# The first mixer's values of k tile 0, multiplied at the start of the kernel

**Profiler page.** One profiled execution on the slowest core, in us unless ns is written; L12 is line 12 of the kernel. 1 busy time (PEld: TensorE's weight loads), 2 busy tenths in 40 slices (PEclk: granted clock), 3 DMA queues, 4 the chain that ended last, 5 costly groups with the idle time before them and its releaser, 6 DMA issues.

```text
span 158.0 us, 2327 instructions; the slowest of 8 cores (155.8 to 158.0 us)
## 1 busy us (share of the span) xinstructions
PE 146.7 (93%) x884; PEld 102.9 (65%) x884; DVE 80.9 (51%) x148; ACT 65.8 (42%) x100; POOL 42.8 (27%) x37
## 2 busy tenths in 40 slices
PE   6997869999999999999999999999999999999930
PEld 4476558888888868873477676685764544475720
DVE  0067458648756654973015033409375963672083
ACT  3315264164256069012147229357399623245000
POOL 6504230340332030000040604707999500000000
PEclk9999968999999999999999999999999999999995
DMA  5999999999999999999968999999999999400002
GB/s 44 246 319 299 329 350 324 313 360 325 351 304 326 255 315 329 318 337 304 292 262 268 296 304 287 304 325 319 329 350 350 326 323 323 109 0 4 0 0 68
DMA packets 12672, 41.80 MB, mean 265 GB/s; under 512 B 1586, under 2 KB 2098, under 8 KB 12660
## 3 DMA queue, kind: packets, MB, share of 16 engines
q1 hardware_dynamic: 11876, 40.39, 80.4%
q10 hardware_dynamic: 784, 1.26, 3.3%
HBM read 41.34 MB, written 0.30 MB: 264 GB/s over the span
## 4 chain that ended last, share of the span: by engine, by line
PE 82%; DMA 8%; DVE 4%; SPq 3%; issue 1%; ACT 1%; DVEq 0%; ACTq 0%
PE ps L900 19%; PE ps L946 9%; DMA tb<-in_stream 8%; PE ps L863 8%; PE ps L896 7%; PE ps L865 7%; PE ps L864 7%; PE ps L1092 5%; PE ps L1038 4%; PE ps L1197 4%; PE ps L1055 2%; PE ps L998 2%; SPq L396 2%; PE ps L1069 1%; PE ps L1004 1%; DVE tb L662 1%
## 5 line engine op out<-in xcount | busy, mean ns | idle before, releaser
L464 POOL TENSOR_TENSOR h_lo<-h_full,h_hi 128x512 fp32r<-128x512 f32 x8 | 12.2, 1530 | 40.4 <-ACT h_full L569 40.4
L652 DVE TENSOR_TENSOR raw_lo<-raw,w_hi 128x1024 fp32r<-128x1024 f32 x9 | 11.8, 1308 | 15.8 <-ACT w_hi L501 15.8
L476 POOL TENSOR_TENSOR c_bc<-raw,c_bc 128x1024 f32<-128x1024 f32 x7 | 17.0, 2427 | 8.2 <-ACT raw L553 7.8
L946 PE MATMUL ps<-raw,ho 128*64 128x512 f32 x64 | 15.2, 602 | 0.0
L745 DVE CUSTOM_DVE_ANT_0 lg<-ps,tb 128x512 f32<-128x512 f32 x12 | 8.2, 689 | 13.3 <-PE ps L998 6.2
L515 ACT ACTIVATE lg<-lg,small 128x512 f32<-128x512 f32 x12 | 8.7, 721 | 13.8 <-DVE small L745 13.7
L501 ACT ACTIVATE w_hi<-raw 128x1024 fp32r<-128x1024 f32 x11 | 11.6, 1056 | 4.9 <-DMA raw<-in_stream 4.9
L900 PE MATMUL ps<-h_hi,w_hi 128*128 128x512 f32 x48 | 13.5, 420 | 0.0
L863 PE MATMUL ps<-w_hi,h_hi 128*128 128x512 f32 x32 | 13.2, 414 | 0.0
L900 PE MATMUL ps<-h_lo,w_hi 128*128 128x512 f32 x48 | 13.2, 393 | 0.0
L865 PE MATMUL ps<-w_hi,h_lo 128*128 128x512 f32 x32 | 12.5, 392 | 0.0
(11 more groups left out here) (177 smaller groups left out, 275.1 us busy)
## 6 DMA issues: line engine op xcount, KB each, us to landing
raw<-in_stream SPq DMA_DIRECT2D x66, 512.0 KB, 15.5
tb<-in_stream SPq DMA_DIRECT2D x4, 512.0 KB, 11.9
before_kt<-in_stream SPq DMA_DIRECT2D x3, 512.0 KB, 8.0
tb<-bias_rows ACTq DMA_DIRECT2D x4, 272.0 KB, 9.9
raw<-in_xlast SPq DMA_DIRECT2D x1, 512.0 KB, 16.4
before_kt<-in_stream SPq DMA_DIRECT2D x1, 256.0 KB, 9.7
tb<-in_xres SPq DMA_DIRECT2D x1, 256.0 KB, 9.7
tb<-in_ln_g SPq DMA_DIRECT2D x2, 128.0 KB, 7.6
```

The lines of the kernel that those rows point to most:

```text
L464: nc.gpsimd.tensor_tensor(hlv[:, k, :], h_full[:, SEQ * (k % 2):SEQ * (k % 2) + SEQ], hhv[:, k, :].bitcast(F32), ALU.subtract).then_inc(hl ...
L476: nc.gpsimd.tensor_tensor(gacc[:, :], slot(PLACE["gate", m]), gacc[:, :], ALU.add).then_inc(gate_used, 1)
L652: nc.vector.tensor_tensor(part(1, n), src, part(0, n).bitcast(F32), ALU.subtract).then_inc(lo_dve, 1)
L946: ins = mm(bank(b)[OWN * half:OWN * half + OWN, :], HO[:, k, :], piece[:, 512 * half:512 * half + 512], start=k == 0, stop=k == KT - 1)
```

**Timings so far.**

- time, median of 3 runs: 160.51 us (160.15 to 161.59)
- the profiled execution's own time: 159.79 us
- its span, slowest core: 158.0 us (the cores: 155.8 to 158.0)
- TensorE busy: 146.7 us, 93%
- VectorE, ScalarE, GpSimd busy: 80.9, 65.8 and 42.8 us
- moved by DMA: 41.80 MB, mean 265 GB/s

**Task.**

```python
def hybrid_layer(x, c, w_in, w_out, ...):                 # x (1, 512, 1024), c (1, 1024)
    shift, scl, gate = jnp.split(c @ w_ada + b_ada, 3, axis=-1)
    h = x * (1 + scl[:, None]) + shift[:, None]
    qa, ka, va, za, qb, kvb, gb, zb = jnp.split(h @ w_in, IN_OFFSETS, axis=-1)
    o_a = dilated_attention(qa, ka, va, ...)              # first mixer, 8 heads of 64
    k_c, v_c, k_s, v_s, k_w, v_w = split(kvb)             # second mixer: 2 groups of 64
    o_b = nsa_attention(qb, compress(k_c), compress(v_c), k_s, v_s, k_w, v_w, sigmoid(gb), ...)
    y = jnp.concatenate([o_a * jax.nn.silu(za), o_b * jax.nn.silu(zb)], axis=-1) @ w_out
    return layer_norm(ALPHA * x + (1 + gate[:, None]) * y, ln_g, ln_b)
```

**Modification.** The weights of the values of k tile 0 take the second half of the rows of piece ("x", 0), whose first half is k tile 0 of x; before, that piece was 256 KB. The other values' weights move up by one k tile, and the piece ("va", 1) is now the one of 256 KB. For k tiles 0 and 1 the piece of x comes ahead of "p1", and "asc" of k tile 1 comes earlier. The twelve matmuls of k tile 0 of the values run at the start, mixed with those of the first phase, in banks 4 to 7; ScalarE and VectorE copy their sums to a new tile vp, and the four sums are added when the values are copied out: two by VectorE in the same instruction, two by GpSimd afterwards. To make room for vp the ring has 14 slots. c is loaded on ScalarE's queue, in two rows on different partitions; VectorE takes over one of the two copies of c_bc and no longer waits for the constants. Eight warm-up matmuls wait for the reductions of k tile 0 and the landing of x.

```diff
-NRAW = 16
+NRAW = 14
-WARM = 3, 9
+WARM = 3, 6, 2, 2, 3
...
-    STREAM += [("ash", 0), ("asc", 0), ("p1", 0), ("x", 0)] if not _k else [("ash", _k), ("p1", _k)]
-    if _k % 2:
-        STREAM += [("x", (_k + 1) // 2)]
-    if _k:
-        STREAM += [("asc", _k)]
+    if _k == 0:
+        STREAM += [("ash", 0), ("asc", 0), ("x", 0), ("p1", 0)]
+    elif _k == 1:
+        STREAM += [("ash", 1), ("asc", 1), ("x", 1), ("p1", 1)]
+    else:
+        STREAM += [("ash", _k), ("p1", _k)] + [("x", (_k + 1) // 2)] * (_k % 2) + [("asc", _k)]
...
-    STREAM += [("va", _m), ("w1", 2 * _m), ("w1", 2 * _m + 1)] + [("gate", g) for g in ((), (0, 1), (2, 3, 4), (5, 6, 7))[_m]]
+    STREAM += [("va", _m + 1), ("w1", 2 * _m), ("w1", 2 * _m + 1)]
+    STREAM += [("gate", g) for g in ((), (0, 1), (2, 3, 4), (5, 6, 7))[_m]]
...
+VA_ROUNDS = {0: (1,), 2: (2, 3), 4: (4, 5), 6: (6, 7)}
...
 def lo_on_pool(n):
-    return n in VA[1:3]
+    return n in VA[2:4]
...
         @block.sync
-            sp.dma_start(c_row.rearrange("p (a b) -> p a b", a=16), crow.rearrange("(a b) -> a b", a=16)[None])\
-                .then_inc(c_in, 16)
...
         @block.gpsimd
-            split_lo(VA[1])
+            split_lo(VA[2])
...
-            split_lo(VA[2])
+            split_lo(VA[3])
...
-            for m in range(3, KT):
+            for m in range(3, KT - 1):
                 gate_sums(m)
+            for t in range(2):
+                pool.wait_ge(va_act, t + 1)
+                nc.gpsimd.tensor_tensor(va[:, t, :], va[:, t, :], vp[:, SEQ * t:SEQ * t + SEQ], ALU.add)\
+                    .then_inc(va_pool, 1)
+            gate_sums(KT - 1)
...
         @block.scalar
+            for half in range(2):
+                act.dma_start(c_rows[half].rearrange("p (a b) -> p a b", a=16),
+                              crow[SEQ * half:SEQ * half + SEQ].rearrange("(a b) -> a b", a=16)[None]).then_inc(c_in, 16)
...
             for k in range(KT):
-                split_hi(k)
+                if k >= 2:
+                    split_hi(P1[k])
...
                 scaled(h_full[:, SEQ * (k % 2):SEQ * (k % 2) + SEQ], src, k).then_inc(hf_set, 1)
+                if k < 2:
+                    split_hi(P1[k])
+                if k == 0:
+                    for t in range(2):
+                        act.wait_ge(vp_done, t + 1)
+                        nc.scalar.activation(vp[:, SEQ * t:SEQ * t + SEQ], bank(4 + t), ACT.Copy).then_inc(vp_act, 1)
...
         @block.vector
-            dve.wait_ge(small_in, 32)
+            dve.wait_ge(small_in, 16)
...
             for k in range(KT):
                 ada(k, 0)
-                if k:
-                    split_lo(k)
+                if k >= 2:
+                    split_lo(P1[k])
                 ada(k, 1)
                 if k == 0:
-                    split_lo(k)
+                    f = split_cols(VA[0])
+                    src = landed(dve, SPLIT[VA[0]])
+                    nc.vector.tensor_copy(part(0, VA[0])[:, f], src[:, f]).then_inc(v0_hi, 1)
+                    split_lo(VA[0])
                     dve.wait_ge(row_mm, 1)
                     nc.vector.tensor_copy(trow, ps[0:16, 0:TROW]).then_inc(row_set, 1)
+                if k < 2:
+                    split_lo(P1[k])
+                if k == 0:
+                    for t in range(2, NT):
+                        dve.wait_ge(vp_done, t + 1)
+                        nc.vector.tensor_copy(vp[:, SEQ * t:SEQ * t + SEQ], bank(4 + t)).then_inc(vp_dve, 1)
...
-                        nc.vector.tensor_copy(va[:, t, :], bank(VA_BANK[t])).then_inc(va_dve, 1)
+                        nc.vector.tensor_tensor(va[:, t, :], bank(VA_BANK[t]), vp[:, SEQ * t:SEQ * t + SEQ], ALU.add)\
+                            .then_inc(va_dve, 1)
...
         @block.tensor
+            pe.wait_ge(ada_set, 1)
+            warm_up(WARM[2])
+            pe.wait_ge(ada_set, 2)
+            warm_up(WARM[3])
+            landed(pe, ("x", 0))
+            warm_up(WARM[4])
...
+            def early_values(which_w, which_h):
+
+                hi_wait(pe, VA[0])
+                pe.wait_ge(hh_set, 1)
+                if which_w:
+                    lo_wait(pe, VA[0])
+                if which_h:
+                    pe.wait_ge(hl_set, 1)
+                w, h = part(which_w, VA[0])[:, split_cols(VA[0])], (hhv, hlv)[which_h]
+                for t in range(NT):
+                    ins = mm(bank(4 + t), h[:, 0, P * t:P * t + P], w, start=not which_w and not which_h,
+                             stop=which_h == 1, skip_group_check=True)
+                    if which_h:
+                        ins.then_inc(vp_done, 1)
+
+            early_values(0, 0)
+            early_values(1, 0)
+            main(0, 0, 0, P1_BANKS[4:])
+            early_values(0, 1)
+            main(0, 1, 0, P1_BANKS[4:]).then_inc(w_used, 1)
+            main(0, 0, 1, P1_BANKS[4:])
+            for which_w, which_h in ((0, 0), (1, 0), (0, 1)):
+                ins = main(0, which_w, which_h, P1_BANKS[:4])
+            ins.then_inc(w_used, 1)
+            for k in range(1, KT - 1):
                 for which_w, which_h in ((0, 0), (1, 0), (0, 1)):
...
+                    ins = main(k, which_w, which_h, P1_BANKS)
                 ins.then_inc(w_used, 1)
...
                 if i < 8 and i % 2 == 0:
-                    project_va(i)
+                    project_va(VA_ROUNDS[i][0])
                     turn(i - 2)
-                    project_va(i + 1)
+                    for j in VA_ROUNDS[i][1:]:
+                        project_va(j)
```

More of the change, by code:

```diff
@@ L69 @@
 for _k in range(KT):
-    STREAM += [("ash", 0), ("asc", 0), ("p1", 0), ("x", 0)] if not _k else [("ash", _k), ("p1", _k)]
-    if _k % 2:
-        STREAM += [("x", (_k + 1) // 2)]
-    if _k:
-        STREAM += [("asc", _k)]
+    if _k == 0:
[4 more added lines that the diff above has]
+        STREAM += [("ash", _k), ("p1", _k)] + [("x", (_k + 1) // 2)] * (_k % 2) + [("asc", _k)]
 STREAM += [("ka", m) for m in range(2)] + [("q", k) for k in range(KT)]
 for _m in range(4):
-    STREAM += [("va", _m), ("w1", 2 * _m), ("w1", 2 * _m + 1)] + [("gate", g) for g in ((), (0, 1), (2, 3, 4), (5, 6, 7))[_m]]
+    STREAM += [("va", _m + 1), ("w1", 2 * _m), ("w1", 2 * _m + 1)]
+    STREAM += [("gate", g) for g in ((), (0, 1), (2, 3, 4), (5, 6, 7))[_m]]
 STREAM += [("z", k) for k in range(KT)] + [("wo", r) for r in range(KT)]
 PLACE = {u: n for n, u in enumerate(STREAM)}
-SPLIT = [u for u in STREAM if u[0] in ("p1", "ka", "va")]
+SPLIT = [u for u in STREAM if u[0] in ("p1", "ka", "va") or u == ("x", 0)]
 SPLIT_NO = {u: n for n, u in enumerate(SPLIT)}
-KA, VA = ([n for n, u in enumerate(SPLIT) if u[0] == kind] for kind in ("ka", "va"))
+P1, KA, VA = ([n for n, u in enumerate(SPLIT) if u[0] == kind] for kind in ("p1", "ka", "va"))
+VA = [0] + VA
+VA_ROUNDS = {0: (1,), 2: (2, 3), 4: (4, 5), 6: (6, 7)}
 PT_SLOT = KA[0]
@@ L99, in lo_on_pool, with split_cols, value_at @@
 def lo_on_pool(n):
-    return n in VA[1:3]
+    return n in VA[2:4]
 def lo_count(n):
     return sum(lo_on_pool(m) == lo_on_pool(n) for m in range(n + 1))
+def split_cols(n):
+    return slice(SEQ, PC) if n == 0 else slice(0, SEQ) if SPLIT[n] == ("va", 1) else slice(0, PC)
+def value_at(j):
+    if j < 2:
+        return VA[j], split_cols(VA[j])
+    return VA[1 + j // 2], slice(SEQ * (j % 2), SEQ * (j % 2) + SEQ)
 def evac_on_act(n):
@@ L154, in build @@
         vb = sb("vb", NT * 256)
+        vp = sb("vp", NT * SEQ)
         with nc.sbuf_tensor("before_tb", [P, (EARLY - IN_KT) * PC], F32R) as before_tb:
@@ L198, in build @@
         gacc = c_bc
-        c_row = pt[0:1, 5 * SEQ:5 * SEQ + D]
+        c_rows = [pt[HD * half:HD * half + 1, 5 * SEQ:5 * SEQ + SEQ] for half in range(2)]
         hid_rows = h_full[:, 0:2 * CMP_HID]
@@ L242, in build @@
         P1_BANKS = (4, 5, 6, 7, 2, 3, 1, 0)
-        small_in, c_in, gbw_sem, late_in = (sem(n) for n in ("small_in", "c_in", "gbw_in", "late_in"))
+        small_in, consts_in, c_in, gbw_sem, late_in = (sem(n) for n in ("small_in", "consts_in", "c_in", "gbw_in", "late_in"))
         raw_in = [sem(f"raw_in{b}") for b in range(NRAW)]
@@ L262, in build @@
             sem(n) for n in ("w1_used", "hid_set", "ht_done", "he_set", "hs_set", "c2_done", "kch_set", "kcl_set", "vc_set"))
-        va_done, va_act, va_dve = sem("va_done"), sem("va_act"), sem("va_dve")
+        va_done, va_act, va_pool, va_dve = (sem(n) for n in ("va_done", "va_act", "va_pool", "va_dve"))
+        v0_hi, vp_done, vp_act, vp_dve = (sem(n) for n in ("v0_hi", "vp_done", "vp_act", "vp_dve"))
         gate_scaled, gate_used, gate_done, g1_set = (sem(n) for n in ("gate_scaled", "gate_used", "gate_done", "g1_set"))
@@ L288, in landed, with hi_wait @@
             return slot(n)
+        def hi_wait(eng, n):
+            eng.wait_ge(*((hi_set, n) if n else (v0_hi, 1)))
         def lo_wait(eng, n):
@@ L307, in part @@
             return w_hi[:, o:o + PC]
```

(103 more changed lines are left out.)

2 lines of the change are left out of this document (1 added, 1 removed).

**Forecast.** TensorE was taken as full from 25 us, with the stream's landing limiting k tile 7. Gain 2.8 - 1.0 us, minus 0.5, about 1.3 us: 159.2 us predicted, range 157.6 to 161.0.

**Effect.** The kernel now needs 2.6% more time.

The change makes the kernel slower: 163.25 and 164.67 us, against 160.15 us (median of 5) before; the ratio is 1.026, 95% interval 1.017 to 1.035. The median of all five runs of the changed kernel, 177.2 us, is not the measure: a ratio here leaves out the runs in which some cores were at a clock of 0.81 to 0.84 (three of these five) and those over 1.5% above the fastest of their kernel.

A forecast was written before the change was run, and what follows sets the result against it.

The forecast's parts named there:

- the 2.8 us fit in: Head, ahead of k tile 1: twelve values matmuls at 0.23 us each, 2.8 us, fit into about 4.1 us there.
- The room: Ahead of and in k tile 1: 2.3 us waiting for input plus slow first products, about 4.1 us to be filled.
- the 3.7 us of the prediction: K tile 1: its first eight products, at a clock of 0.66, take 3.7 us where later passes take 1.9.
- full from 25 us on: TensorE from 25 us on: no idle time, so a matmul taken out there is worth its time.
- The stream issued 0.4 us earlier returns part: Head: c's row leaves the stream's queue, and 0.4 us earlier issue offsets part of 0.8 us for 256 KB more.
- The limit at k tile 7: First phase, k tile 7: input ready at 56.5 us, TensorE there at 56.6; it starts 0.4 to 0.8 us later.
- The values stage: After the first scores: 2.8 us less matmul time, with about 1.0 us given back to a new wait.
- a new wait of about 1 us: Values stage: GpSimd's low part is ready 7.5 us after the first scores; TensorE would need it after 6.5 us.
- The rest of the chain moves as a whole: After the values stage: all else shifts together; added sums on GpSimd end before the values are used at 138 us.
- the last weights with 14 slots: Late in the stream: the last weights still have slack with the ring at 14 slots.
- The strongest counter-case: K tile 7: idle time ahead of it lowers the clock, costing 1.8 us and giving 161.0 us; no separate chance given.
- the 1.5 us that it took from the trace: Ahead of k tile 7: about 1.5 us of idle time now, said to lower the clock there.

**Why the prediction was wrong.**

**Main cause.** The kernel is slower, 1.026 times the kernel before, since its attention scores start later: the latest core starts them at 85.8 us, 82.3 us before. Two parts of the change delay the head, the work ahead of them. One is the load of c: moved from the head of the stream's queue to ScalarE's queue beside it, it lets TensorE start its first products with c at 4.5 to 6.1 us in place of 3.0, makes the constants behind it late too, and all that is queued behind, slow warm-ups included, shifts. With c put back ahead of the stream alone, the first scores came 2.2 us earlier in the mean and 2.6 us on the latest core, and the ratio fell to 1.006 (1.001 to 1.010). The other is the order of VectorE's queue: two copies of the early sums, waiting for TensorE, stand ahead of the reductions of k tile 1. With these copies on ScalarE alone, the 1.6 us that TensorE waited ahead of k tile 1 on every core were gone, and the first scores came 1.9 us earlier in the mean and 1.5 us on the latest core; the time did not show it clearly (1.017, 1.007 to 1.027). With both, six of ten runs were at 1.004 and four were slower, 162.3 to 165.0 us.

**The step that failed: "the 2.8 us fit in".** The prediction found some 4.1 us of idle and slow time ahead of k tile 1, laid 2.8 us of matmuls over it, and took all else in the head as unchanged. The two new orders, of the transfers and of VectorE's queue, were not followed through. K tile 1 was to start as early as its pieces landed; it started at 26.3 us on core 7 (20.0 before), with its pieces there. The chain of waits runs from the last early product over VectorE's copies, two reductions, three steps of ScalarE and back, 6.4 us, without a transfer in it. ScalarE's last step, the rounding of the weights, stands there because the change put it behind the scaling; that part was not tested by itself.

The room was misread as well. It was taken from core 3, the slowest: there TensorE waited 2.3 us ahead of k tile 1 and then took 3.5 us for a pass that takes 1.9 us at the upper level (the 3.7 us of the prediction count the start of the next pass), 3.9 us in sum. On cores 0 and 4 it did not wait there at all, and on cores 1 and 6 for 0.2 and 0.7 us. Nor was TensorE full from 25 us on: five of the eight cores waited 0.2 to 0.9 us at a time ahead of k tiles 2 to 6.

**"The stream issued 0.4 us earlier returns part": the sign was wrong.** Moving c off the stream's queue was booked as a gain. It was one of the two costly parts of the change, and the one whose repair shows in the time.

**The limit at k tile 7 did not appear.** K tile 7 was to start 0.4 to 0.8 us late, for 256 KB more ahead of its last piece. The head was later by more than that, so every piece was there: 59.2 us from k tile 1 to the first scores on all cores. With both delays repaired the landing showed on four of the eight cores, as waits of 0.2 to 2.0 us in sum, most of it ahead of k tiles 2 and 3 and 0.2 us ahead of k tile 7. So a limit by the landing stands behind the room, as argued, and mainly at another place; but the core that came latest there did not meet it, it was late by a slow start.

**The values stage was sized right.** The prediction had a gain of 2.8 us, less a new wait of about 1 us for GpSimd's low part. The wait is 1.0 us on all cores, and from the first scores to the end it is 73.8 to 73.9 us on cores 0, 2 and 3, 1.7 to 1.8 us less than the 75.6 before.

**"The rest of the chain moves as a whole" failed on the slow cores.** TensorE waits for none of the last weights with 14 slots, as said; the small transfer behind them has no such slack. The bias of the gate reached VectorE's queue late, and TensorE waited 1.4 us on core 7. Issued two pieces earlier, it made no core wait. The kernel before with the shorter ring shows the same wait, 1.05 us on one core, so the ring takes part. The DMA engines' idle time around 82 us, 1.0 us in the mean of the cores before and 6.8 us after, is 4.2 us with both delays of the head repaired: the rest comes with the later head. Waits of up to 0.8 us for VectorE's normalisation, on the cores with the latest head, were not followed further.

**The strongest counter-case named a mechanism that did not act there.** It was a clock lowered by idle time ahead of k tile 7, 161.0 us. But the 1.5 us that it took from the trace are VectorE's wait for its piece: TensorE did not wait ahead of k tile 7. In the profiled execution of the changed kernel the granted clock is 1.00 on every core from 20 to 150 us; its slow matmuls are those of a clock not yet raised at the start. The mechanism is real in this kernel, at another place: in two of the experiments' profiles a core waited 2.3 us for the bias of the gate, its clock then fell to the lower level for some microseconds, and it ended over 4 us behind the other seven. The range, 157.6 to 161.0, did not hold 163.25, and slower by over 1% had been given 0.11.

**What to carry to other kernels.**

Before idle time of one engine is counted as room, read it on all cores and follow what the added work makes the other engines do in it: a copy out of PSUM that waits for the new products holds up everything behind it in its engine's queue, here the inputs of the next tile. The first small load, which everything waited for, did better here ahead of the bulk on the same queue than beside it on another. And a later small transfer behind the bulk has its own slack, to be read apart from that of the last weights.

**What the hardware showed that was not expected.**

- Two transfers of 2 KB each, issued at 0.74 to 1.5 us on ScalarE's queue while the first 512 KB pieces went out on SyncE's, let their matmuls begin at 4.5 to 6.1 us; issued ahead of the pieces on SyncE's queue, at 0.74 to 1.4 us, they let them begin at 3.0 us on eight of eight cores (with both repairs of the head on six, and at 3.2 and 3.5 us on the other two). They were issued as early in both cases. The Trainium skill, "DMA: Bandwidth & Descriptors", section "Queues, rings and completion order", says that each DMA engine goes round-robin between the queues that have work, packet by packet. The late c agrees with that; no run shows the single packets.
- The level of TensorE's clock at the start shows in the durations alone: 0.24 us and 0.13 us a record for the same warm-up matmuls, on two cores, while the granted clock reads 1.00 in windows of core 7 from 10 to 20 us. The Trainium skill, "TensorE: Matmul & The Clock Gate", section "What's actually happening", gives 1.2 GHz as the default level of an idle array and 2.4 GHz as the busy one. The factor of nearly two between the durations agrees.
- The same warm-ups can help or cost. On a core at the upper level seven of them took 1.83 us and the four first products behind them 1.17 us; without them four products took 1.87 to 2.07 us on every core. At the lower level they took 3.35 us and ended 2.7 us after the input that they were to bridge to.
- An idle TensorE can lose its clock late in the kernel: on two cores a wait of 2.3 us was followed by a granted clock of 0.50 and 0.68 in the mean from 146 to 150 us, and 32 small matmuls took 1.90 and 1.98 us, 1.15 us elsewhere. After waits of 1.4 and 1.8 us at the same place, on two other cores, it stayed at 1.00 and they took 1.15 us.
- Two products of one row each with c, now on partitions 0 and 64, take 2.08 us; on one partition they took 3.78 us. In the kernel with c back on SyncE's queue both are seen from the same start, 3.0 us.
